# Weight-sum stores issued by GpSimd instead of SP in a Strassen-type gate/up stage

**Profiler page.** The page is one execution under the profiler, slowest core; times in us unless marked ns, Lnnn a source line. Parts: engine busy times, 40 slices in busy tenths (PEclk is TensorE's granted clock), DMA queues, the critical chain, the costliest instruction groups (busy, mean ns, idle before and its releaser), DMA issues.

```text
span 1171.6 us, 15791 instructions; the slowest of 8 cores (1154.0 to 1171.6 us)
## 1 busy us (share of the span) xinstructions
PE 1093.1 (93%) x5980; PEld 940.3 (80%) x5980; DVE 720.3 (61%) x973; ACT 459.0 (39%) x844; POOL 376.1 (32%) x254
## 2 busy tenths in 40 slices
PE   7999797798998999989999979998999999999996
PEld 5787676686776888878888857887999988999996
DVE  6886767786888878744546785775655434431102
ACT  7843223233333334434445643454454332330001
POOL 0446557666776443200002143421230312000001
PEclk9999898898998999989999989999999999999998
DMA  8416664565544343158688641041121300799830
GB/s 264 153 36 177 168 176 114 173 150 183 180 153 144 117 135 117 41 193 268 193 271 257 181 118 47 4 140 61 40 93 43 107 28 19 243 336 331 306 124 19
DMA packets 81371, 172.89 MB, mean 148 GB/s; under 512 B 9360, under 2 KB 19600, under 8 KB 81168
## 3 DMA queue, kind: packets, MB, share of 16 engines
q1 hardware_dynamic: 81296, 171.88, 47.1%
HBM read 140.88 MB, written 30.97 MB: 147 GB/s over the span
## 4 chain that ended last, share of the span: by engine, by line
PE 63%; DVE 13%; DMA 9%; POOL 5%; ACT 4%; SPq 3%; issue 3%; DVEq 0%; ACTq 0%; POOLq 0%
PE ps L1178 13%; PE ps L1015 11%; PE ps L1016 11%; PE ps L1017 11%; PE ps L1339 7%; DMA op_sum<-wg 6%; PE ps L1361 3%; POOL op_sum L2656 2%; DVE op_lo L2019 2%; DVE down_ops L2061 2%; DVE h_fixed L2157 2%; PE ps L1206 2%; PE ps L1149 1%; PE ps L1319 1%; DVE wd_low L2054 1%
## 5 line engine op out<-in xcount | busy, mean ns | idle before, releaser
L2019 DVE TENSOR_TENSOR op_lo<-op_sum,op_hi 128x512 fp32r<-128x512 f32 x117 | 134.9, 1176 | 78.5 <-POOL op_sum L2656 72.9
L1015 PE MATMUL ps<-operands_a,op_hi 128*128 128x512 f32 x352 | 138.5, 393 | 9.6 <-DVE operands_a L2048 7.5
L1016 PE MATMUL ps<-operands_a,op_hi 128*128 128x512 f32 x352 | 137.5, 391 | 0.0
L1017 PE MATMUL ps<-operands_a,op_lo 128*128 128x512 f32 x352 | 137.5, 391 | 0.0
L1015 PE MATMUL ps<-down_ops,wd_high 128*128 128x512 f32 x308 | 124.4, 404 | 13.0 <-DVE wd_low L2054 7.8
L1015 PE MATMUL ps<-operands_b,op_hi 128*128 128x512 f32 x240 | 99.5, 414 | 36.4 <-ACT h_fixed L1556 30.1
L1536 ACT ACTIVATE op_hi<-op_sum 128x512 fp32r<-128x512 f32 x117 | 73.6, 630 | 137.5 <-POOL op_sum L2656 81.5
L1017 PE MATMUL ps<-down_ops,wd_low 128*128 128x512 f32 x308 | 122.8, 399 | 0.0
L1016 PE MATMUL ps<-down_ops,wd_high 128*128 128x512 f32 x308 | 122.8, 399 | 0.0
L1016 PE MATMUL ps<-operands_b,op_hi 128*128 128x512 f32 x240 | 98.1, 409 | 0.0
L1017 PE MATMUL ps<-operands_b,op_lo 128*128 128x512 f32 x240 | 98.0, 408 | 0.0
(11 more groups left out here) (292 smaller groups left out, 2413.8 us busy)
## 6 DMA issues: line engine op xcount, KB each, us to landing
down_raw<-kept_h SPq DMA_DIRECT2D x66, 256.0 KB, 4.5
w<-wg SPq DMA_DIRECT2D x22, 512.0 KB, 10.8
w<-wu SPq DMA_DIRECT2D x22, 512.0 KB, 10.9
w<-wd SPq DMA_DIRECT2D x22, 512.0 KB, 4.7
kept_h<-h_first SPq DMA_DIRECT2D x40, 256.0 KB, 5.0
wd_raw<-kept_sums SPq DMA_DIRECT2D x32, 256.0 KB, 3.6
wd_raw<-wd SPq DMA_DIRECT2D x24, 256.0 KB, 5.1
a_raw<-wg SPq DMA_DIRECT2D x22, 256.0 KB, 3.1
```

The source lines that it names most:

```text
L1015: pe.matmul(out, wa, xa, start=start, stop=False, skip_group_check=True)
L1016: pe.matmul(out, wa, xb, start=False, stop=False, skip_group_check=True)
L1017: return pe.matmul(out, wb, xa, start=False, stop=stop, skip_group_check=True)
L2019: dve.tensor_tensor(op_lo[:, op_slot(op), :, :], op_fp32(c, op), op_hi[:, op_slot(op), :, :].bitcast(F32), ALU.subtract).then_inc(op_ready, 1)
```

**Timings so far.**

- median of 3 runs: 1169.62 us (1167.15 to 1170.9)
- time of the profiled execution: 1173.79 us
- its span (slowest core; all cores): 1171.6 us (1154.0 to 1171.6)
- PE, DVE, ACT, POOL busy: 93%, 61%, 39%, 32%
- granted clock, mean of the slowest core: 0.971
- DMA queues: one of hardware descriptors, 171.88 MB; two of instructions
- chain that ended last: PE 63%, DVE 13%, DMA 9%, POOL 5%, ACT 4%, SPq 3%

**Reference program.**

```python
def swiglu(x, w_gate, w_up, w_down):
    return (jax.nn.silu(x @ w_gate) * (x @ w_up)) @ w_down
...
h = x + 0.5 * rms_norm(swiglu(rms_norm(x, ff1_pre_g), ff1_w_gate, ff1_w_up, ff1_w_down), ff1_post_g)
mix, rows = token_mixer(rms_norm(h, mix_pre_g), past, ...)
h = h + rms_norm(mix, mix_post_g)
h = h + 0.5 * rms_norm(swiglu(rms_norm(h, ff2_pre_g), ff2_w_gate, ff2_w_up, ff2_w_down), ff2_post_g)
```

**Patch.**

`keep_sums` moves from SP's program to GpSimd's. GpSimd issues the four stores of a chunk's sums in the same chunk, between the scaling of the first silu half and the S4 addition of the next chunk. The order of the transfers that stay on SP is as before. The memory places and the counts of the semaphores are the same.

```diff
@@ block.sync
-            def keep_sums(g):
-                size = sum_part(g)[2]
-                sp.wait_ge(s_added, len(SUMS) * (g + 1))
-                for block, n in (("S1", 1), ("S3", 0), ("S2", 2), ("S4", 3)):
-                    sp.dma_start(kept_sums[SUMS.index(block), g, :, 0:size], sum_place(g, n)[:, 0:size]).then_inc(sums_out[g % 2], 16)
...
                 load_second("A22", n)
-                if FIRST_SUM <= n - 1 < FIRST_SUM + SUM_GROUPS:
-                    keep_sums(n - 1 - FIRST_SUM)
                 if FIRST_SUM <= n < FIRST_SUM + SUM_GROUPS:
                     load_sums(n - FIRST_SUM)
@@ block.gpsimd
+            def keep_sums(g):
+                size = sum_part(g)[2]
+                pool.wait_ge(s_added, len(SUMS) * (g + 1))
+                for block, n in (("S1", 1), ("S3", 0), ("S2", 2), ("S4", 3)):
+                    pool.dma_start(kept_sums[SUMS.index(block), g, :, 0:size], sum_place(g, n)[:, 0:size]).then_inc(sums_out[g % 2], 16)
+
             for c in range(FIRST + 1, HIDDEN):
...
                 scale_silu(c, 0)
+                if FIRST_SUM <= c < FIRST_SUM + SUM_GROUPS:
+                    keep_sums(c - FIRST_SUM)
                 if more:
                     op_add(c + 1, "S4")
```

**Outcome.** Run time stayed within half a per cent, up by 0.43%.

| | before | after |
|---|---|---|
| median | 1169.63 us (8 runs, 1166.27 to 1173.09) | 1174.51 us (8 runs, 1172.87 to 1177.85) |
| ratio to before | | 1.0043, 95% interval 1.0025 to 1.0061 |
| profiled execution | 1173.79 us | 1174.2 us |
| spans of the cores in the profile | 1154.0 to 1171.6 us | 1165.3 to 1172.4 us |

The change costs 4.9 us, 0.43%. The forecast had 17 us.

What follows compares the result with a forecast made beforehand. The prediction took a loop through GpSimd, not TensorE alone, to bind the chunks with sums: 48 issues at 0.95 us, 46 us, less 28 us of filled waiting, add 18 us to 1169.6, about 1187 us, range 1166 to 1207 us.

Steps and rivals of the forecast that it cites:

- The loop through GpSimd is what binds these chunks: Chunks making weight sums: silu, scaling, S4, second scaling, S3, sums and next S1 form a loop; unhidden additions before S4 lengthen it.
- An issue by GpSimd costs 0.95 us: Four store issues per chunk on GpSimd, 48 in all, estimated at 0.95 us each, 46 us together.
- The issues fill 28 us of waiting for A12: After GpSimd's scaling, the issues fill its 28.2 us of waits for A12, leaving 18 us in the loop.
- The way to the other side, short issues hidden in the wait and A12 earlier on top, 1160 us: GpSimd issues at 0.45 us, 22 us, hide wholly in 28 us; earlier A12 saves more; over 0.3% faster: chance 0.18.

**Why the prediction had the sign right and the size wrong.**

The main cause of the slowdown: in the twelve chunks with weight sums each core goes round a closed loop through GpSimd, and the change put four transfer issues, 2.19 us together, into it in every chunk, 12 x 2.19 = 26 us in all, while the waits for a weight load that they filled were only 20 us on an average core. Three small multiplications of 2.21 us in the same place, with no issue by GpSimd, gave ratio 1.0049, the change itself 1.0043. The same issues moved a few lines up, into the time in which GpSimd idles for silu, gave 1160.12 us, 14 us less than the changed kernel.

- **The loop through GpSimd is what binds these chunks** (scaling of silu, the weight sum S4, second scaling, S3, the sums for the down projection, S1 of the next chunk, and from there back to silu): right. With eight issues of half the size in place of four, GpSimd spent 4.17 us more per chunk at that place, 50.0 us in all, and the time rose by 53.7 us. The figures that the prediction gave for TensorE and GpSimd over the twelve chunks, 274 and 198 of 310 us, reach past those chunks; from 110 to 385 us it is 239 and 181 of 275 us, which says the same.
- **An issue by GpSimd costs 0.95 us:** wrong, and this is the term that made the forecast miss. It was set between an SP issue of 0.45 us and a GpSimd operation of 1.26 to 1.74 us, and it measured 0.54 to 0.55 us. The 48 issues are 26 us and not 46. The Trainium skill, page "DMA: Bandwidth & Descriptors", section "SWDGE vs HWDGE vs iDMA", says that transfers issued by GpSimd have their descriptors computed by code on its own cores, and those of SP by dedicated hardware. The trace agrees: the page of the profile lists a software queue with 11.54 MB, and GpSimd does nothing else while it issues.
- **The issues fill 28 us of waiting for A12** (the late half of the gate weights, which S4 needs): the mechanism was right, since the wait vanished from all cores, but 28.2 us was read from the one slowest core. The eight cores had 15.6 to 27.3 us, 20.2 on average. In the two profiles the change pushed all cores towards one time (1165.3 to 1172.4 us in place of 1154.0 to 1171.6). At the end of the gate and up chunks core 5, which had waited 15.6 us, had lost 14.1 us, where 26 less its wait is 11; core 7, which had waited 27.3 us, had gained 1.4 us, where the same sum gives a gain of 1. With the measured price and the average wait the sum is 26 - 20 = 6 us. The cores lost 8 us on average, so some 2 us stay open. That the kernel's time, set by its slowest core, rose by only 4.9 us is in part because the cores now end closer together, so 6 against 4.9 us is partly luck. With core 7's 28.2 us and the measured price the sum would have come out as a gain of 2 us, so the two wrong terms partly cancelled.
- **The way to the other side, short issues hidden in the wait and A12 earlier on top, 1160 us:** the issues were nearly as short as that asked for, but an earlier A12 brought nothing, since GpSimd came to S4 only after its issues. The gain is real once they stand elsewhere. With the stores back on SP, but behind the A12 load, the wait for A12 fell from 20.2 to 6.7 us and the kernel took 1153.56 us, ratio 0.9874 (0.9823 to 0.9925). SP's wait for the sums and the four issues behind it are only part of what had held A12 back: with both off SP and the issues in GpSimd's idle time ahead of the scaling, 13.9 us of the wait for A12 were left. Why the other 7 us went only with the stores behind A12 was not tested.
- **Crowding of the operand loads by the loads of the sums' sources, which SP now issues earlier,** was not in the forecast. It is there (ScalarE waits 27.7 us on core 3 for A22, the late half of the up weights, and 13.6 us before on core 7) and does not bind: with the source loads held back as before, that wait was 15.6 us on the slowest core and the ratio still 1.0089 (1.0041 to 1.0136).

**What to carry to other kernels.**

An issue costs its time on the engine that makes it, so ask first whether that engine's next operation stands on the loop: the same four issues cost 14 us or nothing by being placed behind or ahead of one operation. When a store stands ahead of a load that is waited for, putting it behind the load on the same queue may do more than another engine can (here 21 us better than the change as made, 7 us better than the best place found on GpSimd). When spans differ by core, read a wait that is to be filled on all cores: the slowest one overstates what filling it gives the others, and they become the slowest next.

**What the runs showed of the hardware that was not expected.**

- VectorE can be kept from its turn for several GpSimd operations in a row. Where GpSimd goes from its issues into S4 without a pause, VectorE's following pair of subtractions took 5.2 to 8.2 us in most chunks, a single one up to 6.54 us; the shortest take 0.67 to 0.69 us. GpSimd's S3 and first sums meanwhile ran at 1.25 to 1.28 us in place of 1.74. It came in the three kernels with issues between the first scaling and S4. It did not come in the four with the issues ahead of the scaling, with multiplications in that place, or with no issue by GpSimd at all; in those four the largest single subtraction was 1.8 us. The Trainium skill, page "SBUF — State Buffer", section "Who interferes with whom", says that a VectorE instruction with two inputs in SBUF contends with a GpSimd instruction that reads SBUF, over a port pair that is an exclusive lock. Away from the issues the traces agree, with both engines by turns (1.74 us for GpSimd's operations, 3.40 us for VectorE's two). After the issues a subtraction of 6.54 us spans four to five GpSimd operations, so there VectorE did not get its turn after each of them. Why is open.
- With each store cut into halves, GpSimd issued seven stores of 96 or 128 KB in 3.78 us, and the eighth started 1.8 to 2.3 us later, in every chunk of core 6. A store landed 1.9 to 2.8 us after its issue there, so several of the seven had landed before the eighth started. What held it was not tested.
